# Odd expert chunks requested by ScalarE, even ones by SyncE

**Profiler page.** How to read it: one execution, slowest core, us unless ns; L and a number is a source line. 1 busy time by engine, 2 the same in 40 slices (tenths; PEclk the granted TensorE clock), 3 DMA queues, 4 the chain that set the end, 5 groups by cost and what they waited for, 6 DMA issues and landing times. The chain is left out here.

```text
span 2710.1 us, 32139 instructions
## 1 busy us (share of the span) xinstructions
PE 2474.0 (91%) x13613; PEld 1712.5 (63%) x13613; DVE 1071.1 (40%) x2322; ACT 611.2 (23%) x1035; POOL 2.2 (0%) x8
## 2 busy tenths in 40 slices
PE   7999999899888999898889999889898789999996
PEld 3588888699766899777864433333588754333432
DVE  3423254466764356527734121111158542111112
ACT  2232243445320345312101100101112111111100
POOL 0000000000000000000000000000000000000000
PEclk9899999899999999999998999999899989999998
DMA  7722232145431445250028999999520068999995
GB/s 282 264 93 96 77 123 94 63 137 179 152 135 52 155 172 187 95 166 32 17 81 370 427 427 428 428 427 389 176 97 17 1 279 355 428 427 427 427 428 238
DMA packets 131563, 599.34 MB, mean 221 GB/s; under 512 B 11724, under 2 KB 24854, under 8 KB 106006
## 3 DMA queue, kind: packets, MB, share of 16 engines
q1 hardware_dynamic: 130000, 591.87, 55.1%
q10 hardware_dynamic: 1414, 5.33, 0.6%
HBM read 594.03 MB, written 3.15 MB: 220 GB/s over the span
## 5 line engine op out<-in xcount | busy, mean ns | idle before, releaser
L145 DVE TENSOR_TENSOR n_w_low<-weights,n_w_high 128x512 fp32r<-128x512 f32 (+1 forms) x376 | 249.8, 667 | 281.7 <-ACT n_w_high L139 281.5
L158 PE MATMUL ps<-n_NH,n_w_high 128*128 128x256 f32 (+1 forms) x1056 | 343.7, 325 | 2.5 <-DVE n_w_low L145 2.3
L158 PE MATMUL ps<-n_NL,n_w_high 128*128 128x256 f32 (+1 forms) x1056 | 342.9, 325 | 0.0
L158 PE MATMUL ps<-n_NH,n_w_low 128*128 128x256 f32 (+1 forms) x1056 | 342.9, 325 | 0.0
L139 ACT ACTIVATE n_w_high<-weights 128x512 fp32r<-128x512 f32 (+1 forms) x376 | 229.3, 613 | 429.0 <-PE ps L158 381.8
L2782 PE MATMUL ps<-more,XT 128*64 128x512 f32 x1120 | 302.8, 604 | 11.6 <-DMA weights<-in_moe_w_up 7.5
L2782 PE MATMUL ps<-weights,XT 128*64 128x512 f32 x928 | 257.6, 598 | 10.0 <-DMA weights<-in_moe_w_up 7.6
L158 PEld LDWEIGHTS ps<-n_NH,n_w_high 128*128 128x128 f32 x1056 | 200.9, 190 | 20.2 <-DVE n_w_low L145 1.5
L158 PEld LDWEIGHTS ps<-n_NH,n_w_low 128*128 128x128 f32 x1056 | 200.9, 190 | 16.3
L158 PEld LDWEIGHTS ps<-n_NL,n_w_high 128*128 128x128 f32 x1056 | 200.9, 190 | 16.1
L2782 PEld LDWEIGHTS ps<-more,XT 128*64 128x64 f32 x1120 | 94.6, 139 | 176.3 <-issue 175.6
(11 more groups left out here) (560 smaller groups left out, 3478.2 us busy)
## 6 DMA issues: line engine op xcount, KB each, us to landing
more<-in_moe_w_up SPq DMA_DIRECT2D x38, 2048.0 KB, 31.3
more<-in_moe_w_down SPq DMA_DIRECT2D x38, 2048.0 KB, 28.8
weights<-in_moe_w_gate SPq DMA_DIRECT2D x32, 2048.0 KB, 29.5
more<-in_moe_w_gate SPq DMA_DIRECT2D x32, 2048.0 KB, 31.1
weights<-in_moe_w_up SPq DMA_DIRECT2D x26, 2048.0 KB, 29.8
weights<-in_moe_w_down SPq DMA_DIRECT2D x26, 2048.0 KB, 30.4
weights<-in_w_in SPq DMA_DIRECT2D x20, 2048.0 KB, 8.5
weights<-in_mod_w SPq DMA_DIRECT2D x18, 2048.0 KB, 8.4
```

What stands on the lines that cost most here:

```text
L145: dve.tensor_tensor(low, self.source(q), high.bitcast(F32), ALU.subtract).then_inc(self.low_ready, 1)
L158: ins = pe.matmul(out, a, b, start=(first and i == 0), stop=(last and i == 2))
```

**Old kernel.**

- time, median of 3 runs: 2716.97 us (2716.75 to 2726.13)
- the profiled execution's own time: 2711.97 us
- its span in the trace: 2710.1 us
- TensorE busy: 2474.0 us (91%)
- VectorE busy: 1071.1 us (40%)
- ScalarE busy: 611.2 us (23%)
- DMA queue q1 (SyncE's): 591.87 MB, 55.1% of 16 engines
- DMA queue q10: 5.33 MB, 0.6%
- request to landing of an expert chunk, median: 28.8 us (down) to 31.3 us (up)
- one request on SyncE's queue, alone in its piece: 0.33 to 0.43 us
- ScalarE's copies into XT, one a batch: at 1609.43 and 1668.21 us
- TensorE, a pair of gate or up chunks: 32 matmul records, two every 0.43 us

**Reference program.**

```python
N_EXPERTS, TOP_K, EXPERT_FF = 32, 2, 512        # two layers, D_MODEL = 1024

def hierarchical_moe(x, w_rg, b_rg, w_re, b_re, w_gate, w_up, w_down):
    ...                                          # group and two experts of each token, and their gates
    y = grouped_expert_mlp(xt, expert_id, gate, w_gate, w_up, w_down)

def block_mlp(args):                             # inside grouped_expert_mlp
    xb, e = args
    h = jax.nn.silu(xb @ w_gate[e]) * (xb @ w_up[e])
    return h @ w_down[e]                         # then scaled by the gate and added to the token's row
```

**Change tried.** In the first round of a layer's expert stage, chunks 10, 12, ... 94 are still asked for by SyncE, each behind its own wait on `used`. Chunks 9, 11, ... 95 are asked for by ScalarE, each behind the same kind of wait, at six places of its batch. The first nine chunks and the later rounds stay with SyncE.

```diff
+        def refill(eng, n):
+            if first and n < CPB * NB:
+                eng.wait_ge(used, n - NS + 1)
+                load_expert_chunk(eng, S, l, n // CPB, n % CPB, NS)
+
         @block.sync
         def _(sp):
+            if first:
+                for n in range(NS + 1, CPB * NB, 2):
+                    refill(sp, n)
+                return
+
             def refill_slots(i):
...
             for j in range(CPB):
                 if j >= NS:
                     sp.wait_ge(used, j - NS + 1)
-                if j >= NS or not first:
-                    load_expert_chunk(sp, S, l, 0, j, NS)
+                load_expert_chunk(sp, S, l, 0, j, NS)
             each_batch(sp, 1, refill_slots)
...
                 act.wait_ge(used, CPB * i + 2)
                 act.activation(hidden, ps[:, 4, :], ACT.Silu).then_inc(silu_ready, 1)
+                refill(act, CPB * i + 9)
                 act.wait_ge(turned, PAIRS * i + 1)
                 act.activation(hT[:, 0], ps[:, 4, :].rearrange("p (f t) -> p f t", f=4), ACT.Copy).then_inc(ht_ready, 1)
                 act.activation(hidden, ps[:, 6, :], ACT.Silu).then_inc(silu_ready, 1)
+                refill(act, CPB * i + 11)
+                refill(act, CPB * i + 13)
                 act.wait_ge(gates_ready, i + 1)
...
                             act.activation(hT[:, 1], ps[:, 6, :].rearrange("p (f t) -> p f t", f=4),
                                            ACT.Copy).then_inc(ht_ready, 1)
+                            refill(act, CPB * i + 15)
+                        elif half == 1:
+                            refill(act, CPB * i + 17 + 2 * p)
```

**Estimate beforehand.** The prediction took DMA transfers, not TensorE, to bound the expert stages. From 2717 us it added 0 us for ScalarE's requests and 2 x 3 = +6 us for late odd chunks at stage ends: 2723 us, range 2709 to 2742.

**Effect.** The kernel needs nearly the same time, 0.5% more.

The kernel takes 2731.23 us after the change (2721.48 to 2736.18, 7 runs), against 2716.97 us before (2713.8 to 2726.13, 7 runs). The ratio is 1.005, with a 95% interval of 1.0032 to 1.0067: by that ratio the kernel is slower by 13.6 us, give or take 5.

What follows compares the result with a forecast made beforehand.

Steps and rivals of the forecast that it cites:

- The transfers set the pace, so parallel issue gains nothing: Expert stages: DMA engines are full at 427 GB/s, a batch's 25.2 MB takes 58.9 us, and SyncE isn't the limit.
- No cost on ScalarE: ScalarE's batch: six requests of about 0.4 us, 2.4 us in all, fit in its idle gaps and cost 0 us.
- The even chunks run about one pair ahead: Expert stages: even chunks lead by about one pair; a stage's last odd ones land 4.9 us apart, not 9.8 a pair.
- 4 to 7 us late: Two odd chunks of each batch are asked for this much later, behind the second Silu and a down product.
- the queues to share evenly: Expert stages: an assumption that both queues share evenly, under which even chunks run about one pair ahead.
- Half of up to 6 us a layer: End of each layer's expert stage: TensorE ends up to some 6 us later; half is taken, 2 x 3 = +6 us.
- the 3 us forecast for a layer: End of each expert stage: TensorE's delay as taken into the forecast, 3 us in each of two layers.
- the unhalved 12 us: Slow side, both expert stages: the full 12 us of TensorE delay and a rate 0.5% lower come to 2734 us.
- a higher rate from interleaving: Expert transfers: two queues move 431 to 434 GB/s, gaining 9 to 15 us, near 2705 us; chance of faster 0.12.

**Why the prediction was right in its mechanism and short in its size.**

**Main cause.** The change makes the kernel slower by 13.6 us (ratio 1.005, 1.0032 to 1.0067), and the main cause is the order in which the chunks, the 2 MB expert matrices, land at the end of each expert stage. TensorE needs an even chunk and its odd partner together. With the even ones in SyncE's queue and the odd ones in ScalarE's, the even ones run ahead, and the last odd ones come alone, some 4.9 us apart, faster than TensorE can take their pairs (6.9 us). TensorE is then busy for 17.0 and 17.2 us past the last landing in the two layers, against 12.2 us before: +9.8 us. Another 1.9 us are transfers that end later in layer 2, together 11.7 us. With the split kept for three quarters of each stage and the last two batches asked for by one queue in order, that stretch was 12.2 us and the kernel took 2718.5 us beside 2716.4 before. With both queues used to the end but the two chunks of each pair asked for together, it was 12.2 us too.

**The transfers set the pace, so parallel issue gains nothing: right.** The DMA engines moved 426 to 428 GB/s in the middle of the stage before and after, and 431.5 us pass from chunk 9's request to the last landing in layer 1 in both. The Trainium skill, in "DMA: Bandwidth & Descriptors", section "Issuing engines are not separate DMA queues", says that requests from different engines run on the same 16 DMA engines and save only the time of issuing. The trace agrees, with 427 GB/s from one queue or two, and a request of 0.33 to 0.45 us.

**No cost on ScalarE: right.** Its idle times of 3.02, 5.24, 2.87 and 1.37 us at the end of a batch are those of before. With all twelve requests of a batch on ScalarE, in order, the kernel took 2717.2 us, no slower than before within 0.2%.

**The even chunks run about one pair ahead: the term that came out too small.** They ran two pairs ahead: chunk 94 landed at 1894.1 us, with chunk 91 at 1894.4. The first pair comes from the earlier release of even slots, the second from the two late requests of each batch, for the chunks 11 and 15 behind its first. The prediction named them, as 4 to 7 us late, but added nothing for them; they came 4.1 to 8.9 us late. With those two on time the even chunks ran one pair ahead (chunk 94 landed at 1888.5 us, with chunk 93 at 1888.6), the stretch past the last landing fell from 17.0 and 17.2 to 15.1 us, and the kernel took 2723.4 us instead of 2731.2. The prediction also took the queues to share evenly. They do: two chunks asked for on them at such times land within 0.3 us of each other. The same page of the Trainium skill, section "Queues, rings and completion order", has each DMA engine go round the queues that have work, packet by packet, which is what these landings look like; the packets' own order was not read here.

**Half of up to 6 us a layer: near for one pair ahead, by luck.** Neither the 6 us nor the halving had a working. With odd chunks 4.9 us apart and 6.9 us of TensorE's work for a pair, TensorE falls 2.0 us behind at each landing that follows so closely: by this estimate 2.0 us for one pair ahead and 4.0 for two. The runs showed 2.9 us with the late requests put right and 4.8 and 5.0 us with the change; the 0.8 to 1.0 us above the estimate weren't taken apart. So the 3 us forecast for a layer fit the one pair that the prediction assumed, and the forecast of 2723 us is what the kernel took with the two requests on time. The kernel as changed ran two pairs ahead and took 2731.2 us, inside the range of 2709 to 2742, with less than half of the change foreseen. That the unhalved 12 us lie close to the 11.7 us of the two stages is luck as well, as 1.9 of these are of another kind. The chances were 0.58 for within 0.5% and 0.30 for slower; the ratio of 1.005 lies on the line between them.

**The most likely way to a faster kernel, a higher rate from interleaving:** it didn't happen; the rate from chunk 9 on was 423 GB/s before, and 423 and 421 after.

Two things stay open. Of the 1.9 us by which the transfers of layer 2 end later, about 1.0 us falls in its first 40 us from chunk 9's request (378 and 421 GB/s in the two halves, where 394 and 427 were moved before; an estimate from these rates). In layer 1 the same requests lost nothing there, and no run shows why. And the ratios are mostly somewhat above what the stretches add up to (13.6 us against 11.7 for the change, 9.0 against 5.4 with the even chunks held back). Both sums lie inside the intervals, and the stretches outside the expert stages differ by several us between traces whatever the kernel.

**What to carry to other kernels.**

Where transfers are the limit, a second queue adds no rate, but it does change which transfer ends first. If a consumer needs two chunks together, ask for both on one queue in the order of use. Asking for both at the same moment on two queues also kept the order here, but it held back one chunk of each pair and cost about as much as it saved over the split with the odd ones on time (2724.1 us against 2723.4). Check the order at the end of the stage, where the work left behind the last landing is the price, and not in the middle, where it cost little that TensorE had lost the head start it has over the transfers when a stage begins. And give every delay that you name a term in the sum: here two late requests were named, put at nothing, and turned one pair of chunks ahead into two.

**What the runs showed that was not expected.**

A kernel can fall behind for most of a stage and lose almost nothing. With the odd chunks left to ScalarE for the first three quarters of each stage alone, TensorE's second batch took 58.8 us instead of 51.8, yet a batch of 51.8 us near the end gave the time back and the kernel was within 0.3% of the one before. And two requests a batch of 0.33 us or so, placed 4.1 to 8.9 us late, fall in ScalarE's idle time and leave the DMA engines full, yet they account for 1.9 and 2.1 us behind the last landings of the two layers, through the order of landings alone. With them on time the kernel took 7.8 us less.
